# Fifteen of the 256 gate and up tiles loaded by three transfers each

## The chip, the cores and the metric

The kernel runs on one core of one Trainium2 chip. The metric is the device time of one execution in microseconds. Three runs of the kernel before gave a median of 1599.84 us (1599.15 to 1599.86).

## What is computed

A decoder trunk of two layers on 256 positions of width 1024, in fp32. Each layer norms its input, projects it, runs three token mixers side by side (a state space scan, dilated window attention, attention to 256 memory tokens), merges them and adds the result. Then a channel mixer is added: a dense SwiGLU in layer 0, and in layer 1 a SwiGLU of eight experts of which each position uses two. The change lies in the experts:

```python
def swiglu(h, w_gate, w_up, w_down):
    return (jax.nn.silu(h @ w_gate) * (h @ w_up)) @ w_down

def moe_swiglu(h, w_router, w_gate, w_up, w_down):
    logits = (t @ w_router).astype(F32)
    top_v, top_i = lax.top_k(logits, TOP_K)
    wts = jax.nn.softmax(top_v, axis=-1)
    gate = jnp.sum(jax.nn.one_hot(top_i, N_EXPERTS, dtype=F32) * wts[..., None], axis=1)
    for e in range(N_EXPERTS):
        ye = swiglu(t, w_gate[e], w_up[e], w_down[e]).astype(F32)
        out = out + gate[:, e:e + 1] * ye
```

The gate and up weights of an expert are 1024 x 3584 each, its down weights 3584 x 1024, all fp32: 352 MB for the eight experts, each byte read once.

## The kernel before

The program is written engine by engine, with semaphores. SP (SyncE) issues almost all loads, in the order in which PE (TensorE) uses them. The experts come last, after some 770 us of mixers and the dense layer.

An expert is worked in two halves, h = 0 to 15 over the eight experts, each half with 1792 of the 3584 hidden columns. For a half expert the loads are 8 gate tiles, 8 up tiles and 7 down tiles. A gate or up tile ("hidden" in the code) is 128 rows by 1792 columns, 896 KB, one row of 7 KB to each of the 128 partitions. A down tile is 256 rows of 1024 columns, 1024 KB, 8 KB to each partition. The list `LOADS` (lines 86 to 91) sets the order: the 16 hidden tiles of the first half; then for each half expert t its gate tiles, three down tiles of the half before, its up tiles, and four down tiles of the half before; the last seven down tiles at the end.

There are 19 places for tiles in SBUF: 12 for hidden tiles (`ring_h` with eight, and `memory_place`, `rows_place`, `spare_place`, `hT`) and 7 for down tiles (`ring_d`, which takes six hidden tiles too). The loop in lines 97 to 103 gives each load the place that was filled longest ago. `PRIOR` is the tile that was there before, and `ARRIVALS` is how many loads this place will have had by then:

```python
        LAST_IN[place] = i
        COUNT[place] += 1
        ARRIVALS[tile] = COUNT[place]
```

Each place has a semaphore that a load raises by 16 when it has landed. `arrived` (line 327) gives this semaphore and the value to wait for, 16 times `ARRIVALS`.

On SP, `load_hidden` (line 680) waits until PE has used the tile that was in the place (`wait_for_place`, semaphores `hidden_tiles_used` and `down_tiles_used`), works out the source and issues one transfer (line 689). `load_down` (line 691) does the same for a down tile (line 706). The last down tile of all comes in three pieces (line 702). From expert 1 on, the expert's number is read from a register, as the experts are taken in the order of their load.

On PE, `columns_product` (line 1538) goes over the 8 tiles of a gate or up product: it waits for the tile (line 1550), multiplies 32 rows at a time (line 1554) and then raises `hidden_tiles_used`. `down_columns` (line 1603) does the same with the down tiles (lines 1614 and 1624). The two products of a half and the down product of the half before alternate on PE, in the order of the loads. At the very end ScalarE and VectorE take the last result out of PSUM (lines 2327 and 3194), PE scatters it back to the positions (lines 1644 and 1645), VectorE adds it (line 3142) and SP stores the output (line 757).

Of the kernel before, what the change touches and what calls it, by code (L numbers as in the profile page):

```python
# [20 lines left out]
P = 128  # L21
# [11 lines left out]
def decoder_trunk(nc, x_in, mem_in, positions, norm_mix, w_in, a_re, a_im, log_dt, b_re, b_im,  # L33
# [7 lines left out]
    KD = D // P  # L41
# [39 lines left out]
    HALVES, BLOCK = 2 * NE, FE // 8  # L81
# [11 lines left out]
    LAST_IN = {("hidden", r): None for r in range(RH)}  # L93
    LAST_IN |= {("down", (r + 2) % RD): None for r in range(RD)}
    PLACE_OF, PRIOR, ARRIVALS = {}, {}, {}
    COUNT = dict.fromkeys(LAST_IN, 0)
    for i, tile in enumerate(LOADS):
        kind = "down" if i in IN_DOWN_PLACES else tile[0]
        place = min((p for p in LAST_IN if p[0] == kind), key=lambda p: -1 if LAST_IN[p] is None else LAST_IN[p])
        PLACE_OF[tile], PRIOR[tile] = place, None if LAST_IN[place] is None else LOADS[LAST_IN[place]]  # L100
        LAST_IN[place] = i
        COUNT[place] += 1
        ARRIVALS[tile] = COUNT[place]
    assert BLOCK <= BANK and 2 * DOWN_TILES * 2 * P == FE and WIDE == 2 * DOWN_TILES * P
    assert COLS == IN_FULL * BANK + 256 and FF % 256 == 0 and FE % BANK == 0 and NF % 2 == 1
# [5 lines left out]
    def sem(name):  # L111
        if name not in sems:
            sems[name] = ctx.enter_context(nc.semaphore(name))
        return sems[name]
# [4 lines left out]
    with ctx:  # L119
# [171 lines left out]
        place = fb("place", [P, SORTED])  # L291
# [35 lines left out]
        def arrived(tile):  # L327

            ring_, r = PLACE_OF[tile]
            if ring_ == "down":  # L330
                return full_d[r], 16 * (EARLIER[r] + ARRIVALS[tile])
            return full_h[r], 16 * ARRIVALS[tile]

        def hidden_place(n):

            ring_, r = PLACE_OF["hidden", n]
            return ring_d[:, r, 0:WIDE] if ring_ == "down" else hidden_tile(r)

        def hidden_tile(k):

            if k < RH - 4:
                return ring_h[:, k, :]
            return (memory_place[:], rows_place[:], spare_place[:],
                    hT[:].rearrange("p k t -> p (k t)")[:, 0:WIDE])[k - RH + 4]
# [213 lines left out]
        full_h = [sem(f"expert_tile_arrived_{r}") for r in range(RH)]  # L558
        FIRST_PASS = [COUNT["hidden", r] for r in range(RH)]
        full_d = [*full, *up_full, sem("last_place_arrived")]  # L560
# [30 lines left out]
        def _(sp):  # L591
# [72 lines left out]
            def wait_for_place(kind, n):  # L664

                prior = PRIOR[kind, n]
                if (kind, n) == ("hidden", first_in_ring):
                    sp.wait_ge(sem("merged_ready"), 2 * L)
                    sp.wait_ge(sem("mixer_hi_ready"), 2 * L * MIX_TILES)
                if prior is None:  # L670
                    if PLACE_OF[kind, n] in (("down", 0), ("down", 1)):
                        sp.wait_ge(sem("columns_done"), COL_TILES * L)
                    elif PLACE_OF[kind, n] in (("hidden", RH - 2), ("hidden", RH - 1)):
                        sp.wait_ge(sem("logits_done"), 1)
                elif prior[0] == "hidden":
                    sp.wait_ge(sem("hidden_tiles_used"), prior[1] + 1)
                else:
                    sp.wait_ge(sem("down_tiles_used"), prior[1] + 1)

            def load_hidden(n):  # L680

                wait_for_place("hidden", n)
                t, k = n // (2 * KD), n % KD
                w, cols = (moe_gate, moe_up)[n // KD % 2], slice(t % 2 * WIDE, (t % 2 + 1) * WIDE)
                if t // 2 < FIXED:
                    src = w[0][t // 2, k * P:(k + 1) * P, cols]
                else:
                    src = w[0].rearrange("e k n -> (e k) n")[bass.ds(experts_at[t // 2] * D + k * P, P), cols]
                sp.dma_start(hidden_place(n), src).then_inc(arrived(("hidden", n))[0], 16)

            def load_down(n):

# [19 lines left out]
            for t in range(HALVES):  # L712
                if t == 2 * FIXED:
                    load_order()
                for n in range(2 * KD) if t == 0 else range(2 * KD * t, 2 * KD * t + KD):
                    load_hidden(n)
                if t >= 1:
                    load_downs(t - 1, 0)
                    for n in range(2 * KD * t + KD, 2 * KD * (t + 1)):
                        load_hidden(n)  # L720
                    load_downs(t - 1, 1)
# [2642 lines left out]
```

## Time and profile before

| what | value |
|---|---|
| median of three runs | 1599.84 us |
| the profiled execution | 1601.57 us |
| its span, first to last instruction | 1599.7 us |
| PE busy | 1571.6 us, 98% of the span |
| VectorE / ScalarE busy | 655.2 us (41%) / 512.9 us (32%) |
| read from HBM | 474.71 MB, 297 GB/s over the span |
| chain that ended last | PE 81%, VectorE 9%, DMA 6% |

The page gives each engine's busy time for the whole span. The span has two parts with different limits, mixers and experts, so a share over all of it says little on either. The slices, the long stretches and the last 60 us are what a reader looks at here. The DMA share is a mean over sixteen engines: 0.50 can be sixteen engines that are half busy, or eight that are full and eight that have nothing.

### The profile page before, as it was taken

The page shows a single profiled execution, that of the slowest core. Times are in us where ns is not written, and L with a number is a line of the kernel's source. Part 1 is how long each engine was busy: PE and PEld are TensorE (multiplying, and loading weights), DVE is VectorE, ACT ScalarE, POOL GpSimd, SP SyncE. Part 2 cuts the span into 40 slices and gives each one's busy share as a digit, 9 for nine tenths or more (in the row PEclk, how much of TensorE's full clock was granted, in tenths as well). Part 3 has the DMA queues.
Part 4 walks back from the last instruction along what each step waited for, and adds up shares of the span by engine and source line. Part 5 has one row for each costly group of instructions (what it writes and reads, how often), then busy time and mean ns, then how long its engine had stood idle before and what let it go on. Part 6 is the DMA issues. An engine that isn't in the chain of part 4 may idle for free.

```text
span 1599.7 us, 28423 instructions
## 1 busy us (share of the span) xinstructions
PE 1571.6 (98%) x12246; PEld 907.3 (57%) x12246; DVE 655.2 (41%) x1000; ACT 512.9 (32%) x968; POOL 119.7 (7%) x165
## 2 busy tenths in 40 slices
PE   9999999999999999999999999999999999999997
PEld 8777887888888887888433333333333333333322
DVE  7999547677565895557311110111010110111002
ACT  7788565564445676564200000000000000000000
POOL 5242000206000230000000000000000000000000
PEclk9999999999999999999999999999999999999999
DMA  8444434755544454337999999999999999999996
GB/s 251 159 144 156 132 110 167 223 205 184 185 158 158 159 160 141 122 132 275 425 406 406 415 425 425 425 425 426 425 425 425 425 425 425 425 424 426 425 425 269
DMA packets 125802, 477.66 MB, mean 299 GB/s; under 512 B 9900, under 2 KB 34600, under 8 KB 111464
## 3 DMA queue, kind: packets, MB, share of 16 engines
q1 hardware_dynamic: 124872, 474.07, 75.9%
q0 software_dynamic: 704, 1.70, 0.5%
q8 instruction: 98, 1.61, 0.4%
q14 instruction: 32, 0.26, 0.0%
q10 hardware_dynamic: 96, 0.02, 0.0%
HBM read 474.71 MB, written 1.05 MB: 297 GB/s over the span
## 4 chain that ended last, share of the span: by engine, by line
PE 81%; DVE 9%; DMA 6%; issue 2%; SPq 2%; ACT 1%; POOL 0%; DVEq 0%; ACTq 0%
PE ps L1554 29%; PE ps L1624 13%; PE ps L948 11%; PE ps L950 10%; PE ps L949 10%; DVE ring_lo L2453 3%; DMA ring_d<-in_moe_w_down 2%; DMA spare_place<-in_moe_w_gate 2%; DMA ring_h<-in_moe_w_gate 2%; SPq L706 1%; PE ps L1225 1%; PE ps L941 1%; DVE turned L2711 1%; PE ps L1197 1%; DVE z L2669 1%
## 5 line engine op out<-in xcount | busy, mean ns | idle before, releaser
L1554 PE MATMUL ps<-ring_h,xe 128*32 128x448 f32 x3520 | 341.3, 540 | 1.5 <-DMA ring_h<-in_moe_w_up 1.1
L1624 PE MATMUL ps<-ring_d,aT 128*32 128x512 f32 x2240 | 247.7, 593 | 4.8 <-DMA ring_d<-in_moe_w_down 4.7
L1554 PEld LDWEIGHTS ps<-ring_h,xe 128*32 128x32 f32 x3520 | 113.8, 110 | 215.3 <-issue 209.3
L2453 DVE TENSOR_TENSOR ring_lo<-ring,hi_m 128x1024 fp32r<-128x1024 f32 x160 | 190.2, 1231 | 31.8 <-ACT hi_m L1798 31.3
L950 PE MATMUL ps<-hi_m,xT_lo 128*128 128x512 f32 (+1 forms) x528 | 202.6, 384 | 0.0
L1798 ACT ACTIVATE hi_m<-ring 128x1024 fp32r<-128x1024 f32 x160 | 160.6, 1054 | 116.4 <-PE ps L950 113.4
L2295 ACT ACTIVATE gates<-ps 128x1344 f32<-128x1344 f32 (+1 forms) x16 | 18.4, 1152 | 484.0 <-PE ps L1554 484.0
L948 PE MATMUL ps<-hi_m,in_hi 128*128 128x512 f32 (+1 forms) x416 | 164.2, 395 | 4.3 <-DVE ring_lo L2453 3.0
L1624 PEld LDWEIGHTS ps<-ring_d,aT 128*32 128x32 f32 x2240 | 70.5, 110 | 168.1 <-issue 155.1
L949 PE MATMUL ps<-ring_lo,in_hi 128*128 128x512 f32 (+1 forms) x416 | 158.9, 382 | 0.0
L3155 DVE TENSOR_TENSOR acts<-ps,gates 128x448 f32<-128x448 f32 x42 | 23.8, 618 | 263.8 <-PE ps L1554 263.8
L950 PEld LDWEIGHTS ps<-hi_m,xT_lo 128*128 128x128 f32 x528 | 99.2, 188 | 20.1
L3184 DVE SCALAR_TENSOR_TENSOR x<-ps,gate_at,x 128x512 f32<-128x512 f32 x28 | 21.0, 751 | 213.4 <-PE ps L1600 213.4
L948 PEld LDWEIGHTS ps<-hi_m,in_hi 128*128 128x128 f32 x416 | 78.1, 188 | 25.3 <-issue 4.3
L2891 DVE TENSOR_TENSOR lo<-ring,hi 128x2048 fp32r<-128x2048 f32 x33 | 75.8, 2306 | 27.0 <-ACT hi L2156 27.0
L949 PEld LDWEIGHTS ps<-ring_lo,in_hi 128*128 128x128 f32 x416 | 78.3, 188 | 13.9
L2156 ACT ACTIVATE hi<-ring 128x2048 fp32r<-128x2048 f32 x33 | 63.1, 1914 | 26.2 <-PE ps L950 26.2
L948 PE MATMUL ps<-hi_m,xT_hi 128*128 128x512 f32 x176 | 69.6, 396 | 0.8 <-issue 0.8
L948 PE MATMUL ps<-hi,hT_hi 128*128 128x512 f32 x176 | 69.5, 395 | 0.5 <-DVE lo L2891 0.5
L950 PE MATMUL ps<-hi,hT_lo 128*128 128x512 f32 x176 | 68.6, 390 | 0.0
L949 PE MATMUL ps<-ring_lo,xT_hi 128*128 128x512 f32 x176 | 68.5, 389 | 0.0
L949 PE MATMUL ps<-lo,hT_hi 128*128 128x512 f32 x176 | 68.5, 389 | 0.0
(462 smaller groups left out, 1920.3 us busy)
## 6 DMA issues: line engine op xcount, KB each, us to landing
ring_d<-in_moe_w_down SPq DMA_DIRECT2D x111, 1024.0 KB, 23.8
ring_h<-in_moe_w_gate SPq DMA_DIRECT2D x87, 896.0 KB, 23.6
ring_h<-in_moe_w_up SPq DMA_DIRECT2D x81, 896.0 KB, 23.9
ring<-in_w_in SPq DMA_DIRECT2D x50, 1024.0 KB, 5.0
ring<-in_ffn_w_gate SPq DMA_DIRECT2D x22, 512.0 KB, 4.0
ring<-in_ffn_w_up SPq DMA_DIRECT2D x22, 512.0 KB, 4.8
ring<-in_ffn_w_down SPq DMA_DIRECT2D x11, 1024.0 KB, 4.9
memory_place<-in_moe_w_up SPq DMA_DIRECT2D x11, 896.0 KB, 23.7
```

Source lines behind the costliest of these rows:

```text
L948: nc.tensor.matmul(o, x_hi, w_hi, start=first, stop=False, skip_group_check=True)
L949: nc.tensor.matmul(o, x_hi, w_lo, start=False, stop=False, skip_group_check=True)
L950: return nc.tensor.matmul(o, x_lo, w_hi, start=False, stop=end, skip_group_check=True)
L1554: last = nc.tensor.matmul(ps[GROUP * i:GROUP * (i + 1), banks + g, 0:BLOCK].rearrange("p (b j) -> p b j", j=2 * GROUP), xe[:, k, own + GRO ...
L1624: last = nc.tensor.matmul(ps[GROUP * q:GROUP * (q + 1), 4 + half, :], activations(h)[:, 2 * i + odd, GROUP * g:GROUP * (g + 1)], w[:, odd, ...
L1798: nc.scalar.activation(hi_m[:, m % 2, o], ring[:, n % R, o], ACT.Copy).then_inc(sem("mixer_hi_ready"), 1)
L2156: nc.scalar.activation(hi[:, m % H, :], src, ACT.Copy).then_inc(sem("hi_ready"), 1)
L2295: nc.scalar.activation(gates[:, 0:n], ps[:, 0:n, 0:BLOCK], ACT.Silu).then_inc(sem("gates_ready"), 1)
L2453: V.tensor_tensor(ring_lo[:, n % R, o], ring[:, n % R, o], hi_m[:, m % 2, o].bitcast(F32), ALU.subtract).then_inc(sem("mixer_lo_ready"), 1)
L2891: last = V.tensor_tensor(lo[:, m % H, :], src, hi[:, m % H, :].bitcast(F32), ALU.subtract)
L3155: last = V.tensor_tensor(acts[:, g].rearrange("p (b k j) -> p b k j", k=2, j=GROUP), up, gate_, ALU.mult)
L3184: V.scalar_tensor_tensor(x[:, c, o], ps[:, 3, :], gate_at[:, c, e:e + 1], x[:, c, o], ALU.mult, ALU.add).then_inc(sem("added"), 1)
```

## The change

Fifteen tiles, the first gate tile of each half expert from t = 1 to t = 15 (tile numbers 16, 32 and so on to 240), are put on a list `UNEVEN`. Such a tile is loaded by three transfers instead of one: rows 0 to 111, rows 112 to 119 and rows 120 to 127. Each of the three raises the place's semaphore by 16, and the count of that place goes up by 3, so the waits for this tile and for all later tiles of the place have higher values. The order of the tiles, their places and everything on the other engines stay as they are.

```diff
+    UNEVEN = [("hidden", n) for n in range(2 * KD, 2 * KD * HALVES, 2 * KD)]
     COUNT = dict.fromkeys(LAST_IN, 0)
     for i, tile in enumerate(LOADS):
...
         LAST_IN[place] = i
-        COUNT[place] += 1
+        COUNT[place] += 3 if tile in UNEVEN else 1
         ARRIVALS[tile] = COUNT[place]
...
-                sp.dma_start(hidden_place(n), src).then_inc(arrived(("hidden", n))[0], 16)
+                parts = (slice(0, P),)
+                if ("hidden", n) in UNEVEN:
+                    parts = (slice(0, P - 16), slice(P - 16, P - 8), slice(P - 8, P))
+                for rows in parts:
+                    sp.dma_start(hidden_place(n)[rows], src[rows]).then_inc(arrived(("hidden", n))[0], 16)
```

On SP, the start of the second half expert (t = 1) in the kernel before, with the waits in brackets. The first row stands for the eight gate tiles, the next two are down tiles of the first half, and the last are up tiles:

```order
L689 DMA ring_h<-in_moe_w_gate 128x1792 [waits hidden_tiles_used] x8
L706 DMA ring_d<-in_moe_w_down 128x2048
L706 DMA ring_d<-in_moe_w_down 128x2048 [waits columns_done] x2
L689 DMA memory_place<-in_moe_w_up 128x1792 [waits hidden_tiles_used]
L689 DMA rows_place<-in_moe_w_up 128x1792 [waits hidden_tiles_used]
```

And with the change, where line 689 has become 694 and line 706 has become 711:

```order
L694 DMA ring_h<-in_moe_w_gate 112x1792 [waits hidden_tiles_used]
L694 DMA ring_h<-in_moe_w_gate 8x1792 x2
L694 DMA ring_h<-in_moe_w_gate 128x1792 [waits hidden_tiles_used] x7
L711 DMA ring_d<-in_moe_w_down 128x2048
L711 DMA ring_d<-in_moe_w_down 128x2048 [waits columns_done] x2
```

The first gate tile's load is cut in three. The place is waited for once, ahead of the largest piece, and what follows is issued in the same order as before.

On SP from the third half expert on (here t = 2), each load from an expert chosen at run time has an instruction of its own that waits and sets up the address. Before:

```order
L689 ISA [waits hidden_tiles_used]
L689 DMA ring_h<-in_moe_w_gate 128x1792
L689 ISA [waits hidden_tiles_used]
L689 DMA ring_h<-in_moe_w_gate 128x1792
L689 ISA [waits hidden_tiles_used]
L689 DMA ring_h<-in_moe_w_gate 128x1792
```

With the change:

```order
L694 ISA [waits hidden_tiles_used]
L694 DMA ring_h<-in_moe_w_gate 112x1792
L694 ISA
L694 DMA ring_h<-in_moe_w_gate 8x1792
L694 ISA
L694 DMA ring_h<-in_moe_w_gate 8x1792
L694 ISA [waits hidden_tiles_used]
L694 DMA ring_h<-in_moe_w_gate 128x1792
```

Two more such instructions and two more loads stand ahead of the second gate tile; they wait for no semaphore.

## Rows read from the trace of the kernel before

**Rows 1.** The page: busy tenths and GB/s in 40 slices of the span.

```profile
PE   9999999999999999999999999999999999999997
DMA  8444434755544454337999999999999999999996
GB/s 251 159 144 156 132 110 167 223 205 184 185 158 158 159 160 141 122 132 275 425 406 406 415 425 425 425 425 426 425 425 425 425 425 425 425 424 426 425 425 269
```

**Rows 2.** Stretches: us, PE, PEld, DVE, ACT, POOL busy, PEclk, DMA share, GB/s.

```profile
774.00:1538.00 764.00, 762.73 (x7563) 261.50 (x7565) 89.92 (x175) 31.55 (x38) 0.00 (x0) 1.00 1.01 423
...
1250.00:1500.00 250.00, 248.73 (x2462) 85.93 (x2458) 28.09 (x44) 9.33 (x9) 0.00 (x0) 1.00 1.01 425
```

**Rows 3.** PE at the end: one stretch, and its timeline (bracketed: idle time before).

```profile
1538.59:1590.25 51.66, 43.45 (x368) 11.36 (x364) 5.68 (x9) 1.51 (x2) 0.00 (x0) 1.00 0.88 361
...
1540.99 1.92 PE L1624 MATMUL ps<-ring_d,aT 128*32 128x512 f32 x16 [0.47 <-DMA ring_d<-in_moe_w_down]
1544.96 1.92 PE L1624 MATMUL ps<-ring_d,aT 128*32 128x512 f32 x16 [2.05 <-DMA ring_d<-in_moe_w_down]
```

**Rows 4.** The chain that ended last, its last 55 us: start, us, what.

```profile
1544.75 24.64 DMA ring_d<-in_moe_w_down
...
1569.42 1.97 PE ps L1624 x16
...
1571.55 15.01 DMA ring_d<-in_moe_w_down
...
1586.61 3.71 PE ps L1624 x32
```

**Rows 5.** Short stretches at the end; the last two columns are DMA share and GB/s.

```profile
1578.00:1580.00 2.00, 1.48 (x16) 0.29 (x12) 0.00 (x0) 0.00 (x0) 0.00 (x0) 1.00 0.95 380
1580.00:1581.00 1.00, 1.00 (x12) 0.13 (x4) 0.00 (x0) 0.00 (x0) 0.00 (x0) 1.00 0.59 248
1581.00:1582.00 1.00, 0.41 (x8) 0.19 (x8) 0.00 (x0) 0.00 (x0) 0.00 (x0) 1.00 0.50 213
1582.00:1583.00 1.00, 1.00 (x12) 0.31 (x8) 0.00 (x0) 0.00 (x0) 0.00 (x0) 1.00 0.48 205
1583.00:1584.00 1.00, 0.68 (x8) 0.00 (x0) 0.00 (x0) 0.00 (x0) 0.00 (x0) 1.00 0.52 221
1584.00:1585.00 1.00, 0.89 (x9) 0.29 (x13) 0.00 (x0) 0.00 (x0) 0.00 (x0) 1.00 0.49 201
1585.00:1586.00 1.00, 1.00 (x12) 0.13 (x4) 0.00 (x0) 0.00 (x0) 0.00 (x0) 1.00 0.50 199
1586.00:1587.00 1.00, 0.43 (x8) 0.16 (x8) 0.00 (x0) 0.00 (x0) 0.00 (x0) 1.00 0.37 143
1587.00:1588.00 1.00, 1.00 (x16) 0.34 (x12) 0.00 (x0) 0.00 (x0) 0.00 (x0) 1.00 0.14 53
1588.00:1589.00 1.00, 1.00 (x16) 0.30 (x10) 0.00 (x0) 0.00 (x0) 0.00 (x0) 1.00 0.05 18
1589.00:1590.00 1.00, 1.00 (x12) 0.24 (x6) 0.00 (x0) 0.00 (x0) 0.00 (x0) 1.00 0.00 0
```

**Rows 6.** The DMA queues: packets, MB, share of sixteen engines' span.

```profile
DMA packets 125802, 477.66 MB, mean 299 GB/s; under 512 B 9900, under 2 KB 34600, under 8 KB 111464
...
q8 instruction: 98, 1.61, 0.4%
```

**Rows 7.** SP's issues by line (ns min/median/max), time to landing, its longest wait.

```profile
L689 SPq DMA_DIRECT2D ring_h<-in_moe_w_gate x87: 328/1688/4257, 742.5 to 1512.7; - x87
...
DMA to landing us min/median/max: 5.6/23.6/26.5
...
L706 SPq DMA_DIRECT2D ring_d<-in_moe_w_down x111: 328/1682/4024, 792.8 to 1571.6; - x111
...
L702 SPq DMA_DIRECT2D ring_d<-in_moe_w_down x3: 333/333/333, 1574.0 to 1575.0; - x3
...
SPq L689 <- PE ps L1554: 260.7, 117, 12.2
```

## The prediction

> **What bounds the kernel now.** I read the forty slices of the page first, then stretches, then the end. The slices [rows 1] cut the kernel in two. Up to slice 18 the transfers move 110 to 251 GB/s and the DMA digit is 3 to 8. From slice 20 the expert stage streams at about 425 GB/s with the DMA digit at 9 to the end, and PE is at 9 too. So in the second half two resources are full at once, and the stage must be asked which of them ends last.
>
> The long stretches say that PE does not wait while it lasts [rows 2]: from 774 to 1538 us PE is busy 762.73 of 764.00 us, and between 1250 and 1500 us the sixteen DMA engines are full (share 1.01) at 425 GB/s. The two are so evenly matched that neither shows a gap. At 1538 us this changes. The timeline of PE [rows 3] has waits for transfers from 1540.99 us on, 0.47 us there and 2.05 us at 1544.96. From 1538.59 to 1590.25 us PE is busy 43.45 of 51.66 us, so it is 8.2 us idle. The chain that ended last [rows 4] agrees: a down tile lands at 1569.38, PE uses it for 1.97 us, its place is free, the next load into it is issued at 1571.55 and lands 15.01 us later at 1586.56, and behind it stand 3.71 us of PE and some 9 us of other work, ending with the stores. **The last landing sets the end, and PE has 8.2 us in hand.**
>
> Now the DMA engines at the end, microsecond by microsecond [rows 5]. Until 1580 us the share is 0.95. From 1581 to 1586 us it is 0.50, 0.48, 0.52, 0.49, 0.50: half of the sixteen engines work and half have nothing left. Then the rest fades, 0.37, 0.14, 0.05, and nothing after 1589. So eight engines finish about 1580.2 us (the 0.09 above one half in 1580 to 1581 is 0.2 us of eight engines) and the other eight on average at 1587.1 us (0.56 over 0.5 is 1.1 us after 1586), the last of them about 1588.5 us. A tile has arrived when its slowest rows have, so **the late eight pace the end, some 7 us behind the early eight.** The loads are cut evenly (128 rows of 7 KB or 8 KB), so the late ones lose time to something else, little by little. The only other traffic that the queues show [rows 6] is code: 98 packets, 1.61 MB, 0.4% of sixteen engines' span. That is about 102 engine-us, 12.8 us each if eight engines carry it over the whole kernel, and about half of that in the expert stage, the last 850 us. This fits a lag of 7 us, but it is an estimate, and no row names the engines.
>
> **The change, part by part.** It touches 15 tiles, the first gate tile of each half expert from the second half expert on. One transfer of 128 rows becomes three: 112, 8 and 8.
>
> *What moves between engines.* Each 1 MB down tile is 128 packets: 125802 packets less 111464 under 8 KB leaves 14338, and 112 such tiles of 128 are 14336 [rows 6]. So a row is one packet, which one engine carries. The 128 rows give sixteen engines 8 each, 112 rows give them 7 each, and a transfer of 8 rows can occupy eight engines at most. If both small ones go to the same eight, those carry 9 rows of the tile and the other eight 7. The Trainium skill's page "DMA: Bandwidth & Descriptors" (Why a DMA increments its semaphore by 16 and not by 1) says that a load issued from SP runs on the largest count up to 16 that divides its row count, and on the lowest-numbered engines; by it 112 rows use 16, and both 8-row loads the same lowest eight. No row here shows which engines these are.
>
> *The price of a row.* 425 GB/s over sixteen engines [rows 2] is 26.6 GB/s each, and 7168 bytes take 0.27 us. Fifteen tiles move 15 rows: eight engines lose 15 x 0.27 = 4.05 us of work and eight gain as much. Nothing is added to or taken from the bytes.
>
> *What that does to the end.* If the eight that lose rows are the late eight, they end 4.05 us earlier, the last about 1584.4 us instead of 1588.5. The early eight go from 1580.2 to about 1584.2 us, at most 1585.0 if one of them worked to 1581.0. So the last landing moves by 3.5 to 4.05 us. I take 3.9, near the upper end, because the share of 0.95 ahead of 1580 says that the early eight already had small gaps that the added rows fill. The last load's issue at 1571.55 waits for PE's use of the tile landed at 1569.38 [rows 4]. That landing moves with the others, so the issue does too. PE's work is unchanged. The 3.9 us come out of its 8.2 us of idle time after 1538.59, and the 9 us behind its last matmul stay.
>
> *Thirty more issues on SP.* A load's issue takes 0.33 us at least, 1.68 in the median and 4.26 at most [rows 7]; unhindered, as for the three pieces of the last tile, it takes 0.33. I take 0.33 for each extra one, 10 us over 750, because the longer ones stand where the engines are full and issuing waits for them. By the median it would be 50 us. A half expert passes 23 loads, 16 of 896 KB and 7 of 1024 KB, 0.96 MB on average or 2.25 us each at 425 GB/s; so even at 1.68 a load SP has 23 x 0.57 = 13 us to spare in each half expert, and three issues instead of one cost 3.4. Loads land 23.6 us after issue, so no engine runs dry meanwhile. SP also stands 260.7 us waiting for PE to free places of hidden tiles. Hence zero on the path, and if that cover were gone, some microseconds. The added waits are none: PE's wait for the tile now counts 48 instead of 16, and an uneven tile is late by two rows on the engines that have 9, 0.5 us, in a stage where PE works through a backlog.
>
> *Sum.* The profiled execution took 1601.57 us with a span of 1599.7; less 3.9 gives 1597.7 and 1595.8. Its time is 1.7 us above the median of the runs shown, so against the median of 1599.84 the forecast is **1595.9 us**.
>
> **Rivals.**
> 1. *The wrong eight.* If even one of the eight late engines gets the added rows, it ends 4.05 us later and, as the slowest rows decide, so does the kernel: 1603.9 us. This decides from the first common engine on. By that, engine 7 would be among the lowest eight and the time would be this rival's. But two late engines would leave a share of 0.125 where [rows 5] show 0.50, so the trace disagrees.
> 2. *Nothing is moved.* The two small loads go to different eights, or are spread over all sixteen. Then every engine keeps its work and the time stays at 1599.8. The same page (Rules for kernel authors) says that loads to disjoint parts of the partitions go over all sixteen engines anyway and that cutting a load in two is not worth it. By that rule the time would be this one; rows of 7 KB carried whole [rows 6] speak against it for 8 rows.
> 3. *PE takes over.* If PE, not the landings, held the end, less than 3.9 us would come back. Its idle 8.2 us speak against it; a partial gain of 1 to 3 us gives 1597 to 1599.
> 4. *SP takes over.* With 3.4 us more per half expert at the median issue and no spare time, up to 50 us. The 13 us to spare exclude it but for a remainder.
>
> **How the numbers follow.** A measurement of this kernel tells about 0.2%, 3.2 us, from no change. Forecast 0.72 (its own range 1595.3 to 1597.0, mostly a gain above 3.2), the wrong eight 0.12, nothing moved 0.11, PE 0.04, SP 0.01. That the late eight are not the topped-up eight is a judgement and no row's; it carries most of the doubt. Faster by over 0.2%: 0.70 (the forecast but for 0.02 of small gains). Within 0.2%: 0.17 (those, PE, nothing moved). Slower: 0.13 (the wrong eight, SP). The range goes from 1595.2 to 1600.2, from the best of the forecast over the partial gains to the case where nothing moved; it leaves out the slower cases and a little below.
>
> **What would show it.** Right: the share at the end falls from about 1 to near 0 within 2 to 3 us, with no 5 us at one half; the last down tile lands about 1582.6 us; PE's idle time after 1538 us shrinks from 8.2 to about 4.3 us; the time to landing of an ordinary tile falls a little. Wrong: a stretch of one half of 14 to 15 us (the wrong eight), or the same 5 us as now (nothing moved), or issues that grow while the engines' share drops below 1 between 800 and 1500 us (SP).

## The result, and the profile after

The changed kernel took 1698.49 us (median of four runs, 1695.77 to 1701.74) against 1599.85 us for the kernel before on the same chip (four runs, 1599.15 to 1600.64). The ratio is 1.0611, with a 95% interval of 1.0598 to 1.0624: 98.6 us slower, 6.6 us for each of the fifteen tiles. The forecast was 1595.9 us, in a range up to 1600.2.

The page of the changed kernel, PE, DMA and GB/s in 40 slices of its 1696.2 us:

```profile
PE   9999999999999999999999889999977979999787
...
DMA  7444335765535443479999999999999999999995
GB/s 246 150 153 145 128 121 175 231 209 178 193 125 174 150 149 125 134 285 398 382 426 377 367 373 419 358 366 384 398 358 357 410 366 347 374 397 340 355 406 235
DMA packets 126043, 477.67 MB, mean 282 GB/s; under 512 B 10140, under 2 KB 34840, under 8 KB 111704
```

Against [rows 1] and [rows 6] the bytes are the same (477.67 MB, 477.66 before), and there are 241 more packets, 240 of them under 512 B: sixteen for each cut tile. That fits one small packet for each engine of a transfer, sent when its rows are done: 16, 8 and 8 for the three pieces in place of 16 for the whole tile. The DMA digit is 9 to the end, as before. But where the kernel before read 425 in slice after slice, this one reads 340 to 426 up to its last slice. The engines are as full as ever and move less. PE, which stood at 9 up to the last slice, falls below it from slice 23 on.

The stretch of [rows 2], and then one of its dents, which come once in each half expert, in pieces of 4 us (columns as there, the last two are DMA share and GB/s):

```profile
774.00:1538.00 764.00, 709.67 (x6857) 245.49 (x6860) 81.33 (x163) 28.78 (x35) 0.00 (x0) 0.99 1.02 379
...
996.00:1000.00 4.00, 4.00 (x48) 1.60 (x44) 0.00 (x0) 0.00 (x0) 0.00 (x0) 1.00 1.02 428
1000.00:1004.00 4.00, 4.00 (x48) 1.73 (x44) 0.00 (x0) 0.00 (x0) 0.00 (x0) 1.00 1.01 427
1004.00:1008.00 4.00, 2.50 (x27) 0.63 (x16) 1.69 (x3) 0.00 (x0) 0.00 (x0) 1.00 1.05 280
1008.00:1012.00 4.00, 1.92 (x16) 0.42 (x16) 0.00 (x0) 0.00 (x0) 0.00 (x0) 1.00 1.01 206
1012.00:1016.00 4.00, 2.50 (x16) 0.50 (x16) 0.00 (x0) 0.00 (x0) 0.00 (x0) 0.79 1.00 306
1016.00:1020.00 4.00, 2.90 (x20) 0.52 (x16) 0.85 (x1) 0.93 (x1) 0.00 (x0) 0.78 1.03 299
1020.00:1024.00 4.00, 3.30 (x36) 1.44 (x40) 1.83 (x2) 0.10 (x1) 0.00 (x0) 1.00 1.00 418
```

Over the stretch the rate is 379 GB/s where it was 423, and PE is busy 709.67 of 764.00 us where it was 762.73. The dent shows what lies behind the mean: 427 GB/s up to 1004 us, then 280, 206, 306 and 299 for 16 us, then 418 again, all at a DMA share of about 1. Packets are on the engines all that time; they only take longer. The column before the DMA share is the clock granted to TensorE: 1.00 is the upper of its two levels (2.4 GHz), and 0.79 and 0.78 are means of pieces that spent a part at the lower one (1.2 GHz), after PE had been busy for about half of the 8 us before. The time is not lost there: a lone cut tile costs about as much with the clock at 1.00 throughout, as an experiment below shows. SP's timeline shows what went ahead of this dent:

```profile
985.18 18.51 SPq L694 DMA_DIRECT2D ring_h<-in_moe_w_gate  x8
```

These are gate loads of a half expert, which begin with the three pieces of the cut tile; the dent begins some 19 us after their issue. PE waits for what arrives late, and the waits from 740 us on say so:

```profile
PEld ps L1629 <- DMA ring_d<-in_moe_w_down: 60.5, 46, 4.2
PE ps L1629 <- DMA ring_d<-in_moe_w_down: 36.0, 32, 3.3
PEld ps L1559 <- DMA ring_h<-in_moe_w_up: 27.6, 25, 3.8
```

These are many short waits (at most 4.2 us) for tiles of every kind, not only for the cut ones. SP has time left as well. Against [rows 7] its median issue at line 694 is the same (1671 ns, 1688 before), though the longest has grown from 4257 to 10335 ns, and it still waits 184.4 us for PE to free places (260.7 before):

```profile
L694 SPq DMA_DIRECT2D ring_h<-in_moe_w_gate x109: 278/1671/10335, 742.5 to 1607.5; - x109
...
SPq L694 <- PE ps L1559: 184.4, 96, 11.1
```

The end, to be held against [rows 5]:

```profile
1675.00:1676.00 1.00, 0.37 (x8) 0.16 (x8) 0.00 (x0) 0.00 (x0) 0.00 (x0) 1.00 1.01 379
1676.00:1677.00 1.00, 1.00 (x12) 0.26 (x8) 0.00 (x0) 0.00 (x0) 0.00 (x0) 1.00 0.61 244
1677.00:1678.00 1.00, 0.63 (x8) 0.00 (x0) 0.00 (x0) 0.00 (x0) 0.00 (x0) 1.00 0.26 109
...
1680.00:1681.00 1.00, 0.56 (x8) 0.16 (x8) 0.00 (x0) 0.00 (x0) 0.00 (x0) 1.00 0.24 98
...
1682.00:1683.00 1.00, 0.55 (x8) 0.00 (x0) 0.00 (x0) 0.00 (x0) 0.00 (x0) 1.00 0.11 45
...
1684.00:1685.00 1.00, 1.00 (x16) 0.35 (x12) 0.00 (x0) 0.00 (x0) 0.00 (x0) 1.00 0.12 47
1685.00:1686.00 1.00, 1.00 (x12) 0.30 (x8) 0.00 (x0) 0.00 (x0) 0.00 (x0) 1.00 0.01 4
```

There is no longer a half share for 5 us. It is 0.25, as much as four engines, and then 0.12, two engines, and the tail from 1 to nothing still lasts 9 us. So the ends of the engines were not drawn together as forecast, and something else stood behind the 98.6 us. The chain that ended last closes as in [rows 4], with the last whole down tile landing at 1683.03 us:

```profile
1665.71 1.97 PE ps L1629 x16
1667.84 15.19 DMA ring_d<-in_moe_w_down
1683.07 3.71 PE ps L1629 x32
```

### The profile page after: what moved, and what is told of

Same layout as the page of the kernel before. It is cut to its first block, busy times and chain, and to the rows that moved or that the text cites. A ratio compares the mean times of both kernels' runs of the same rounds, so it can differ in the third digit from the quotient of the medians.

```text
span 1696.2 us, 28509 instructions
## 1 busy us (share of the span) xinstructions
PE 1595.9 (94%) x12246; PEld 912.1 (54%) x12246; DVE 655.1 (39%) x1000; ACT 512.8 (30%) x968; POOL 119.8 (7%) x165
## 2 busy tenths in 40 slices
DMA packets 126043, 477.67 MB, mean 282 GB/s; under 512 B 10140, under 2 KB 34840, under 8 KB 111704
## 4 chain that ended last, share of the span: by engine, by line
PE 53%; DMA 23%; SPq 11%; DVE 9%; issue 2%; ACT 1%; DVEq 0%; ACTq 0%
PE ps L1559 15%; DMA ring_h<-in_moe_w_gate 10%; PE ps L953 10%; PE ps L955 9%; PE ps L954 9%; DMA spare_place<-in_moe_w_gate 7%; SPq L694 6%; SPq L711 5%; PE ps L1629 4%; DVE ring_lo L2458 3%; DMA ring_d<-in_moe_w_down 2%; DMA rows_place<-in_moe_w_gate 2%; DMA ring_h<-in_moe_w_up 2%; PE ps L1230 1%; PE ps L946 1%
## 5 line engine op out<-in xcount | busy, mean ns | idle before, releaser
L1559 PE MATMUL ps<-ring_h,xe 128*32 128x448 f32 x3520 | 346.9, 541 | 28.8 <-DMA ring_h<-in_moe_w_gate 14.5
L1629 PE MATMUL ps<-ring_d,aT 128*32 128x512 f32 x2240 | 258.1, 606 | 33.6 <-DMA ring_d<-in_moe_w_down 33.2
L3166 DVE STREAM_TRANSPOSE aT<-acts 128x1344 f32<-128x1344 f32 (+1 forms) x15 | 21.3, 1423 | 144.2 <-PE ps L1629 144.2
L2324 ACT ACTIVATE part_hi<-ps 128x1024 fp32r<-128x1024 f32 x7 | 7.2, 1023 | 211.5 <-PE ps L1629 211.5
```

Source lines behind the costliest of these rows:

```text
L1559: last = nc.tensor.matmul(ps[GROUP * i:GROUP * (i + 1), banks + g, 0:BLOCK].rearrange("p (b j) -> p b j", j=2 * GROUP), xe[:, k, own + GRO ...
L1629: last = nc.tensor.matmul(ps[GROUP * q:GROUP * (q + 1), 4 + half, :], activations(h)[:, 2 * i + odd, GROUP * g:GROUP * (g + 1)], w[:, odd, ...
```

## The experiments

All edits below are to the changed kernel, mostly in the list of row ranges of line 692 (the number that the place's count goes up by, in line 103, follows and is not shown); "+" is against it, and "..." marks lines left out, or parts two kernels. Each kernel was timed against the kernel before on its own chip, where that took 1600.5 to 1601.5 us; a loss or gain is the difference of the medians.

**What in the cut costs: the seven rows, the eight rows, or the cut?** Three other cuts of the same fifteen tiles, and one tile alone.

```diff
-                    parts = (slice(0, P - 16), slice(P - 16, P - 8), slice(P - 8, P))
+                    parts = (slice(0, 112), slice(112, 128))
```

> The fifteen tiles are loaded by two transfers, rows 0 to 111 and 112 to 127. If sixteen engines carry 16 rows, every engine keeps 8 rows of the tile, as before, but the 112 rows still fall to the engines seven by seven. Theory SEVEN (the seven rows an engine put the engines on rows whose places in SBUF or HBM they do not share out evenly, and this is what slows all packets for some 13 us): the loss stays, 6.4 us a tile or 80 to 100 us in all, 1680 to 1700 us. Theory EIGHT (the pieces of 8 rows, with one row each on eight engines, and the shift of load they make, do it): no loss, 1598 to 1602 us. Theory CUT (any cut tile costs, by its extra transfer): one extra transfer instead of two, so about half, 1640 to 1655 us.

Measured: 1691.16 us, ratio 1.0566 [1.0526, 1.0606], a loss of 90.4 us. Its trace counts 10140 packets under 512 B, sixteen more a tile than before, as two transfers on sixteen engines make it; if each shares its rows out evenly, no engine has another load than before. So the shift of load is not what costs these 90 us. Nor does the changed kernel's tail show a shift, for this one's end looks much like it, at 0.24 to 0.26 from 1671 to 1675 us:

```profile
1672.00:1673.00 1.00, 0.79 (x8) 0.29 (x12) 0.00 (x0) 0.00 (x0) 0.00 (x0) 1.00 0.24 102
```

```diff
+                    parts = (slice(0, 64), slice(64, 96), slice(96, 128))
```

> The same fifteen tiles by three transfers of 64, 32 and 32 rows: four, two and two rows to each of sixteen engines, eight together, and as many transfers as in the changed kernel. Theory CUT: 1690 to 1700 us as in the changed kernel. Theory EIGHT: no loss, 1598 to 1602 us, since no engine is loaded differently. Theory SEVEN in its narrow form (only seven does it): 1598 to 1602 us; in its wide form (any other share-out of rows to engines than the usual one does it) a loss of some 30 to 100 us, 1630 to 1700 us, with stretches of 190 to 260 GB/s some 15 us behind each cut tile.

Measured: 1699.87 us, 1.0608 [1.0568, 1.0649], a loss of 99.1 us. Sixteen engines, eight rows each, no piece of 7 or 8 rows, and the full loss.

```diff
+                    parts = (slice(0, 96), slice(96, 112), slice(112, 120), slice(120, 128))
```

> The fifteen tiles by four transfers: 96, 16, 8 and 8 rows. The load of the engines is as in the changed kernel (nine rows on eight engines, seven on the other eight, if the small pieces go to the same eight), but no transfer gives an engine seven rows. Theory EIGHT: a loss as in the changed kernel, 1680 to 1700 us. Theory SEVEN in its narrow form: no loss and the gain that was forecast, 1595 to 1600 us. Theory CUT: more than in the changed kernel, some 145 us, 1740 us.

Measured: 1691.29 us, 1.0574 [1.0556, 1.0593], a loss of 90.5 us. Two, three and four transfers cost 90, 99 and 90 us, so it is not the number of transfers. Theory SEVEN in its narrow form falls with the last two, EIGHT with the first two. What was left: any cut at all, or any share-out of rows other than that of a whole tile.

```diff
-    UNEVEN = [("hidden", n) for n in range(2 * KD, 2 * KD * HALVES, 2 * KD)]
+    UNEVEN = [("hidden", 2 * KD * 8)]
```

> Only one tile is cut in 112, 8 and 8 rows, the first gate tile of half expert 8. If each cut tile costs the same by itself, as the stretches of the changed kernel's trace say, the loss is a fifteenth of 96 us: 1606 us, with one stretch of some 13 us at 190 to 260 GB/s, the rest of the expert stage at 425 GB/s, and PE busy through it since it has some work in hand. If the loss is one of a state that stays once it is entered (the engines out of step from the first cut tile on), it is about half of the 96 us: 1640 to 1650 us. If tiles cost more together than alone, below 1603 us.

Measured: 1606.23 us, 1.0039 [1.0025, 1.0054], a loss of 5.4 us. The stretches show one dent in an otherwise flat stage:

```profile
1142.00:1146.00 4.00, 4.00 (x46) 1.22 (x41) 0.00 (x0) 0.00 (x0) 0.00 (x0) 1.00 1.01 425
1146.00:1150.00 4.00, 4.00 (x42) 1.36 (x38) 0.12 (x1) 0.00 (x0) 0.00 (x0) 1.00 1.07 230
1150.00:1154.00 4.00, 4.00 (x48) 1.30 (x40) 0.64 (x1) 0.00 (x0) 0.00 (x0) 1.00 0.99 246
1154.00:1158.00 4.00, 4.00 (x42) 1.36 (x38) 0.75 (x1) 0.00 (x0) 0.00 (x0) 1.00 1.01 245
1158.00:1162.00 4.00, 4.00 (x42) 1.30 (x38) 0.75 (x1) 0.00 (x0) 0.00 (x0) 1.00 1.00 376
1162.00:1166.00 4.00, 4.00 (x42) 1.30 (x38) 0.17 (x1) 0.00 (x0) 0.00 (x0) 1.00 1.02 422
```

Against 425 the four slow rows lack 195, 179, 180 and 49 GB/s over 4 us each: 2.41 MB, or 5.7 us at full rate. That is the whole loss. PE is busy through the dent at a granted clock of 1.00, on work that it had in hand; the time is lost all the same, since the transfers set the end. The rate recovers by itself, so each cut makes its own dent.

**Where do the engines meet?** Cut by columns, other rows of HBM, and the same reads to other partitions.

```diff
-                for rows in parts:
-                    sp.dma_start(hidden_place(n)[rows], src[rows]).then_inc(arrived(("hidden", n))[0], 16)
+                    parts = (slice(0, 640), slice(640, 1280), slice(1280, WIDE))
+                for part in parts:
+                    sp.dma_start(hidden_place(n)[:, part], src[:, part]).then_inc(arrived(("hidden", n))[0], 16)
```

> The fifteen tiles are cut by columns: three transfers of 128 rows by 640, 640 and 512 columns. Each engine keeps its usual eight rows in each transfer. Theory ROWS (a transfer of other than 128 rows shares its rows out to the engines in another way, and two engines then meet at one port of SBUF or one place in HBM): no loss, 1598 to 1603 us, 425 GB/s throughout. Theory ANY CUT (each tile that is not one transfer costs some 6 us, however it is cut): 1690 to 1700 us.

Measured: 1601.55 us, 1.0006 [0.9996, 1.0015]. Three transfers cost nothing if each has all 128 rows. ANY CUT falls.

In the next kernel no tile is cut; the fifteen tiles are filled from other rows of HBM, so what the experts compute is changed:

```diff
+                    if t % 2:
+                        src = all_rows[bass.ds(first, 2 * P), cols][0:2 * P:2]
+                    else:
+                        src = all_rows[bass.ds(first, P // 2), :].rearrange("p (k n) -> (p k) n", k=2)
+                sp.dma_start(hidden_place(n), src).then_inc(arrived(("hidden", n))[0], 16)
```

> No tile is cut. The fifteen tiles keep their one transfer to 128 partitions, but read other rows of HBM, so what the experts compute is changed: in odd half experts every second row of 256 (a pitch of 28672 bytes in place of 14336), in even ones 64 full rows as 128 halves (a pitch of 7168 bytes, and so the spacing between the engines' addresses that a 64-row piece has). Theory HBM (the spacing of the rows that the engines read side by side is what slows the packets): stretches of 190 to 260 GB/s behind one or both kinds of these tiles, 1630 to 1700 us. Theory SBUF PORT (the engines meet where they write): no loss, 1598 to 1603 us.

Measured: 1600.83 us, 1.0000 [0.9990, 1.0009]. Neither of these two spacings of the rows in HBM costs anything.

The next two read the same rows and differ only in the partitions that they write, contiguous halves in the first and every second one in the other:

```diff
+                    parts = ((slice(0, 64), slice(0, 64)), (slice(64, P), slice(64, P)))
...
+                    parts = ((slice(0, P, 2), slice(0, 64)), (slice(1, P, 2), slice(64, P)))
+                for to, rows in parts:
+                    sp.dma_start(hidden_place(n)[to], src[rows]).then_inc(arrived(("hidden", n))[0], 16)
```

> The fifteen tiles by two transfers of 64 rows, to partitions 0 to 63 and 64 to 127. Theory SBUF PORT: a loss as with 64, 32 and 32 rows, 70 to 100 us, 1670 to 1700 us. Theory HBM: about the same. It stands beside the next kernel, which reads the same rows and writes them elsewhere.

> The fifteen tiles by two transfers of 64 rows that read the same rows as the kernel with 64 and 64 rows, but write them to every second partition: 0, 2, 4 to 126, and then 1, 3, 5 to 127. The rows of these tiles so stand on other partitions and what the experts compute is changed. Theory HBM: the reads are the same, so the loss is the same, 1670 to 1700 us. Theory SBUF PORT: each transfer now reaches all groups of four partitions, so the loss is much smaller, below 1640 us, and none, 1598 to 1603 us, if every engine gets a part of its own; only if the engines' parts overlap there too is it the same.

Measured: 1700.93 us, 1.0609 [1.0564, 1.0654], for the contiguous halves, and 1600.31 us, 0.9996 [0.9987, 1.0006], for every second partition. The same reads, the same number of transfers, 100.6 us apart. In the stretches, the contiguous halves:

```profile
944.00:948.00 4.00, 4.00 (x42) 1.27 (x38) 0.95 (x2) 0.00 (x0) 0.00 (x0) 1.00 1.01 422
948.00:952.00 4.00, 3.60 (x38) 0.94 (x32) 0.86 (x2) 0.00 (x0) 0.00 (x0) 1.00 1.06 273
952.00:956.00 4.00, 1.46 (x20) 0.25 (x12) 0.00 (x0) 0.00 (x0) 0.00 (x0) 1.00 1.00 233
956.00:960.00 4.00, 2.07 (x16) 0.16 (x8) 1.61 (x3) 0.00 (x0) 0.00 (x0) 0.57 1.01 283
```

and every second partition, over the same microseconds:

```profile
944.00:948.00 4.00, 4.00 (x38) 1.24 (x34) 1.04 (x2) 0.00 (x0) 0.00 (x0) 1.00 1.02 420
948.00:952.00 4.00, 4.00 (x40) 1.17 (x36) 0.77 (x2) 0.00 (x0) 0.00 (x0) 1.00 1.02 428
952.00:956.00 4.00, 4.00 (x45) 1.30 (x40) 1.61 (x3) 0.00 (x0) 0.00 (x0) 1.00 1.01 423
956.00:960.00 4.00, 4.00 (x48) 1.43 (x44) 0.00 (x0) 0.00 (x0) 0.00 (x0) 1.00 1.02 424
```

The partitions written by one transfer decide. That settles theory SBUF PORT against HBM as far as the side goes: the loss arises where the rows are written. The Trainium skill's page "SBUF — State Buffer" (Door 1: The DMA port swizzle) states a map that fits: sixteen ports, each for four partitions and the four that lie 32 further on, so that partitions 0 to 63 reach eight ports and 64 to 127 the other eight. The runs agree: 128 rows run at 425 GB/s, and so do 64 in steps of two, while around 64 contiguous rows the rate falls to 233 GB/s. The Trainium skill's page "DMA: Bandwidth & Descriptors" (The descriptor swizzle) states that in a load of 128 partitions each engine writes one port. Which engine wrote which port, no row shows. The pair settles it for the halves; that 112 contiguous rows, which lost 90.4 us with 16 more behind them, lose it in the same way is inferred from the like price and was not tried by itself.

**How much is the cut rows' own, and how much comes after them?**

```diff
+    UNEVEN = [("hidden", n) for n in range(2 * KD * 8, 2 * KD * 9)]
...
+                    parts = (slice(0, 64), slice(64, 128))
```

> All sixteen gate and up tiles of one half expert (t = 8) by two transfers of 64 contiguous rows, the other tiles whole. If 64 contiguous rows reach half of the ports, these 14.7 MB move at about 213 GB/s while they last: 69 us in place of 34.5, a loss of some 35 us plus a few for the way back to full rate, 1636 to 1645 us. If each cut tile costs 6.4 us by itself, as in the changed kernel: 16 times that, 103 us, 1703 us. If the loss is mostly the way back after a cut and not the cut rows' own: below 1620 us.

Measured: 1634.19 us, 1.0207 [1.0190, 1.0224], a loss of 32.7 us, or 2.05 us a tile. The stretch in which the sixteen cut tiles and the down tiles between them are loaded:

```profile
1150.00:1230.00 80.00, 62.27 (x556) 18.25 (x548) 6.67 (x10) 1.51 (x2) 0.00 (x0) 0.94 1.02 239
```

It runs at 239 GB/s, 0.56 of 425. At half rate 896 KB need 2.16 us more than at 425 GB/s, so cut tiles in a row cost about what their own rows cost at half rate. A cut tile by itself costs 5.4 (112, 8 and 8 rows) to 6.7 us (two halves). Its dent is longer than its own rows: 12 us at 240 GB/s is the time of three tiles, so whole tiles next to it are slowed too, and they make up the other 3 to 4.5 us. Why they are stays open. Engines that are out of step after the cut would do it, but that was not tried; and the 2.05 us a tile leave nothing for the whole down tiles that lie between the sixteen.

**The shift without the overlap.** Now the forecast's own steps could be tried, with rows in steps over the partitions. First a cut that shifts nothing:

```diff
+                    parts = (slice(0, P, 2), slice(1, P, 4), slice(3, P, 4))
```

> The same without the shift: 64 rows at every second partition, and 32 rows at every fourth from 1 and from 3, so sixteen engines carry eight rows each. Theory SBUF PORT: no loss and no gain, 1598 to 1603 us, and at the end 5 us with the DMA share at one half, as before. If 32 rows in steps of four overlap at the ports where 64 in steps of two did not: 1630 to 1700 us.

Measured: 1600.17 us, 0.9997 [0.9987, 1.0007]. This also settles SP: three transfers a tile, as many issues as in the changed kernel, cost nothing. Then the shift:

```diff
+                    parts = (slice(0, P, 2), slice(1, P, 4), slice(3, 64, 4), slice(67, 96, 4), slice(99, P, 4))
```

> The change's shift of load without its overlap: the fifteen tiles by five transfers that step over partitions: every second (0, 2 to 126, 64 rows), every fourth from 1 (32 rows), every fourth from 3 below 64 (16 rows), and every fourth from 67 and from 99 (8 rows each, on eight engines). Eight engines carry nine rows of a tile and eight carry seven, as in the changed kernel. If the forecast's shift is right once the engines no longer meet at a port: 1596 to 1598 us, 3 to 4 us less than before, and the share at the end falls from about 1 to near 0 within 3 us with no 5 us at one half. Theory that the ports carry the lag too (the late eight's rows still go to the same eight ports, whoever carries them): no gain, 1599 to 1602 us. If the 16 and 8 rows, which cannot all be at ports of their own, start a slow stretch as the changed kernel's pieces do: 1640 to 1700 us.

Measured: 1620.03 us, 1.0117 [1.0100, 1.0134], a loss of 18.6 us, which none of the three theories had. Dents are left, but short ones; here is one:

```profile
940.00:944.00 4.00, 4.00 (x42) 1.33 (x38) 0.80 (x2) 0.00 (x0) 0.00 (x0) 1.00 1.03 416
944.00:948.00 4.00, 4.00 (x38) 1.24 (x34) 1.08 (x2) 0.00 (x0) 0.00 (x0) 1.00 0.98 293
948.00:952.00 4.00, 4.00 (x42) 1.18 (x38) 0.74 (x2) 0.00 (x0) 0.00 (x0) 1.00 1.01 425
```

Is that the shift, or the rows that engines still write at other engines' ports ("foreign" rows below)? Which rows these are follows from the map cited above and not from a row of a trace. The same with one transfer of 16 rows in place of the two of 8, so with no shift:

```diff
+                    parts = (slice(0, P, 2), slice(1, P, 4), slice(3, 64, 4), slice(67, P, 4))
```

> The kernel that shifted load in steps over the partitions lost 18.6 us. Here its last two transfers of 8 rows (every fourth partition from 67 and from 99) are one of 16 rows (every fourth from 67), so that every engine carries eight rows again, but the 16 rows below 64 and the 16 above still go one to each of sixteen engines, where only eight ports are reached. Theory OVERLAP (each row that an engine writes at another engine's port costs, whether or not load is shifted): by rows at foreign ports, 16 in place of 24 a tile, some 12 us, 1610 to 1616 us. Theory SHIFT (it is nine rows on one eight and seven on the other that costs, as the engines fall out of step): no loss, 1599 to 1603 us.

Measured: 1608.80 us, 1.0043 [1.0029, 1.0057], a loss of 7.5 us, between the two theories. This cut costs without any shift, but less than OVERLAP's share of rows would have it; something else was in the 18.6 us. In three more kernels the engines that take no 8-row transfers carry two rows less of each tile, and none, eight or sixteen of the rows taken from them are foreign rows of the others (in the first two, sixteen and eight rows are not loaded at all):

```diff
+                    parts = (slice(0, P, 2), slice(1, P, 4), slice(3, 32, 4), slice(35, 64, 4))
...
+                    parts = (slice(0, P, 2), slice(1, P, 4), slice(3, 32, 4), slice(35, 64, 4), slice(67, 96, 4))
...
+                    parts = (slice(0, P, 2), slice(1, P, 4), slice(3, 32, 4), slice(35, 64, 4), slice(67, 96, 4), slice(99, P, 4))
```

> The relief of the late eight engines without any overlap. Of the fifteen tiles sixteen rows (every fourth from 67) are left out, so stale rows are multiplied in their place; the rest goes by every second partition (64 rows), every fourth from 1 (32 rows), every fourth from 3 to 31 and from 35 to 63 (8 rows each). If 8-row transfers go to the early eight at their own ports, these keep eight rows and the late eight have six. Forecast's steps right (the late eight pace the end, and are not those that take the 8-row transfers): the late eight end 15 x 2 x 0.27 = 8.1 us earlier, so the early eight, 7 us ahead now, pace the end: 1593 to 1595 us, with no 5 us at one half. The wrong eight (the 8-row transfers go to the late ones): 1599 to 1602 us and the half share lasts 8 us longer. If the lag is of the ports or of the total of bytes: 1.7 MB less at 425 GB/s, 4 us, 1596 to 1598 us.

> As before but only the eight rows in steps of four from 99 are left out; the eight from 67 are loaded by the early eight engines, at the ports of the late eight. Engines carry nine and six rows. Theory OVERLAP: each such transfer slows the packets for some microseconds, 15 times about 0.6 us, so 1602 to 1607 us against the kernel without these rows. No cost of an overlap of one row: 1594 to 1597 us.

> All rows are loaded: ten rows by each of the early eight engines, two of them at the ports of the late eight, and six by each of the late eight. Twice the shift of the changed kernel, with nothing contiguous. Theory OVERLAP: 15 times about 1.2 us above the kernel that leaves these rows out, 1610 to 1616 us. Theory SHIFT (unequal rows throw the engines out of step): as much or more already in the kernel that leaves sixteen rows out, which would then be above 1600 us. No cost: 1595 to 1598 us, faster than the kernel before.

Measured: 1600.94 us, 0.9998 [0.9989, 1.0007]; 1606.02 us, 1.0034 [1.0020, 1.0047]; 1617.70 us, 1.0107 [1.0091, 1.0122]. The losses of the second and third, 5.0 and 16.7 us, lie in OVERLAP's range and 1.7 us above it. The first is the most telling: eight engines lost two rows of each of the fifteen tiles, no row was foreign, and no time was won. Its end:

```profile
1579.00:1580.00 1.00, 0.39 (x8) 0.13 (x8) 0.00 (x0) 0.00 (x0) 0.00 (x0) 1.00 0.54 215
...
1581.00:1582.00 1.00, 0.83 (x8) 0.00 (x0) 0.00 (x0) 0.00 (x0) 0.00 (x0) 1.00 0.21 84
1582.00:1583.00 1.00, 0.73 (x8) 0.29 (x12) 0.00 (x0) 0.00 (x0) 0.00 (x0) 1.00 0.12 49
...
1585.00:1586.00 1.00, 1.00 (x12) 0.26 (x8) 0.00 (x0) 0.00 (x0) 0.00 (x0) 1.00 0.13 49
1586.00:1587.00 1.00, 1.00 (x16) 0.37 (x10) 0.00 (x0) 0.00 (x0) 0.00 (x0) 1.00 0.09 33
```

A share of 0.12 is two engines of sixteen. They work to 1587 us, nearly as late as the last ones of [rows 5]. So it seems that six of the late eight were relieved and two were not, and that these two are among the eight that take the 8-row transfers. To try that:

```diff
+                    parts = (slice(0, P, 2), slice(1, P, 4), slice(3, 19, 4), slice(35, 51, 4))
...
+                    parts = (slice(0, P, 2), slice(1, P, 4))
```

> The kernel that left sixteen rows out took as long as the one before, with a share of 0.12, two engines of sixteen, for the last 5 us in place of eight. So two late engines seem to be among the eight that take the 8-row transfers. Here of these 16 rows 8 are left out too: the transfers of 8 rows become transfers of 4 (partitions 3 to 15 and 35 to 47 in steps of four), which can go to four engines only, so four engines keep eight rows of each of the fifteen tiles and twelve have six. Two pacers among the eight, both outside those four: the end comes up to 8 us earlier, 1592 to 1596 us, and no tail of two engines. Both inside: 1599 to 1602 us, tail of 0.12 as before. One inside: 1599 to 1602 us, tail of 0.06. If the late two are no matter of rows at all: 1599 to 1602 us and a tail of 0.12 or more in any case.

> All 32 rows of the third and fourth kind are left out of the fifteen tiles: only every second partition and every fourth from 1 are loaded, six rows by each of sixteen engines. If the engines' own load sets the end: all end 8.1 us earlier, 1592 to 1594 us, and the last 5 us have the half share again, eight engines, as in the kernel before. If PE or something else sets the end as soon as the transfers come earlier: 1596 to 1600 us.

Measured: 1593.78 us, 0.9961 [0.9947, 0.9974], with four engines left at eight rows, and 1594.19 us, 0.9964 [0.9952, 0.9976], with none. (The time won is that of rows left out, so these are no better kernels.) The end with four engines left at eight rows:

```profile
1577.00:1578.00 1.00, 1.00 (x12) 0.13 (x4) 0.00 (x0) 0.00 (x0) 0.00 (x0) 1.00 0.62 248
1578.00:1579.00 1.00, 0.51 (x8) 0.16 (x8) 0.00 (x0) 0.00 (x0) 0.00 (x0) 1.00 0.45 176
1579.00:1580.00 1.00, 1.00 (x12) 0.26 (x8) 0.00 (x0) 0.00 (x0) 0.00 (x0) 1.00 0.14 55
1580.00:1581.00 1.00, 1.00 (x16) 0.33 (x10) 0.00 (x0) 0.00 (x0) 0.00 (x0) 1.00 0.06 23
1581.00:1582.00 1.00, 1.00 (x16) 0.21 (x8) 0.00 (x0) 0.00 (x0) 0.00 (x0) 1.00 0.00 0
```

The tail of two engines is gone, and the transfers end at 1580.5 us, 8 us before those of [rows 5], as 15 x 2 x 0.27 = 8.1 us says. The packets under 512 B count 24 more a tile than before (10260), as 16, 16, 4 and 4 engines would make it, so the 4-row transfers went to four engines. Relieving the last four engines adds nothing, and with all sixteen relieved alike the half share is back, 0.47 to 0.49 from 1575 to 1579 us. So the two late engines lie among the eight that take 8-row transfers, and not among the four that take 4-row transfers; the other six lie among the eight that take neither.

With this the 18.6 us can be told in part. By the price of a row, nine rows instead of eight on the two late engines end 15 x 0.27 = 4.05 us later. That leaves some 14.5 us for 24 foreign rows a tile, where 16 cost 7.5 us with no shift. Eight a tile cost 1 to 5 us, as the 5.0 us hold a ninth row on the two late engines too. These are estimates that take the two prices as adding up. How the price grows with such rows, and whether the order of the pieces matters, stays open.

## Why the prediction was wrong

*What bounds the kernel now:* right. The late engines pace the end and PE has time in hand: two rows less on twelve engines moved the end of the transfers by 8 us and the time by 6.7 us.

*"Eight engines carry 9 rows of the tile and the other eight 7":* right as far as the counts tell. The 240 more packets under 512 B fit transfers of sixteen, eight and eight engines. One reading behind it was off: the 14338 packets of 8 KB and more are the 111 whole down tiles (14208) and 130 packets of code (98 in q8, 32 in q14), and not 112 tiles, as the last one comes in three smaller pieces. That a row is a packet holds all the same.

*"The price of a row", "Nothing is added to or taken from the bytes":* **this step failed, and it is the one that turned the sign.** The sum took 0.27 us for a row on whichever engine carries it, and the engine for the only resource. The partition that a row is written to is a second one. Cut into contiguous rows, the tile slows transfers to 206 to 306 GB/s for some 16 us, at full engines, and costs 6.6 us; some 2.1 us of it are, by the run of sixteen cut tiles, the price of its own rows at half rate, and the rest falls on tiles next to it. The same number of transfers in steps over the partitions costs nothing (1600.31 against 1700.93 us). The bytes were the same, as the prediction said, but 26.6 GB/s an engine was the rate of transfers over all 128 partitions, the only kind that the stage had before (the three pieces of the last tile are cut by columns). So the trace of before could not show the price of another kind, and it was taken as nothing without a reason. None of the four rivals had it.

*"That the late eight are not the topped-up eight is a judgement and no row's":* this step failed too, for two engines of eight. Rival 1 had said that one common engine is enough to turn the gain into a loss of 4 us. So even without the loss on the SBUF side, 1595.9 us was not to be had: the kernel that relieves eight engines and leaves sixteen rows out won nothing. What makes engines late stays open. The prediction took code for the only other traffic of the queues, but they also show 1.70 MB of loads in q0, 0.5% of sixteen engines' span, and no run varied either.

*Thirty more issues on SP:* right. Two more transfers a tile cost nothing in steps over the partitions (1600.17 us) and by columns (1601.55 us).

*Rival 2, nothing is moved:* wrong; the small transfers went to eight engines, and the kernel that relieved four of these too won 6.7 us. The Trainium skill's page "DMA: Bandwidth & Descriptors" (Rules for kernel authors) advises against two transfers to disjoint halves of the partitions, as they share the same engines; the prediction took that over to pieces of 8 rows. For halves the runs go further than the advice: 0 to 63 and 64 to 127 cost 6.7 us for each tile so cut.

## What to carry to other kernels

A load that runs at full rate as 128 rows need not do so in pieces of contiguous rows (112 and 16, or 64 and 64), even if sixteen engines carry them. If a tile must be cut, cut it by columns or in steps over the partitions (64 rows in steps of two and 32 in steps of four cost nothing here). When a change gives transfers another shape, ask what they then share, and not only how many bytes they move. If the trace of before has no transfer of that shape, their rate is unknown, and the upper bound of its price is not zero. A DMA share of 1 tells that packets are on the engines, and only the GB/s beside it tells how fast they move.

## What was not expected of the hardware

- A tile cut into contiguous rows disturbs more than itself: a lone one (112, 8 and 8 rows) slows the transfers to some 240 GB/s for 12 us, at a DMA share of 1, and costs 5.4 us, where sixteen in a row (two halves each) cost 2.05 us each.
- The same 64 rows written to every second partition cost nothing (0.9996 against 1.0609).
- Early and late engines are not split as 8-row transfers split them: by the shares at the end, two of the eight late ones are among the eight that take 8-row transfers, and none among the four that take 4-row transfers.
